# Modulation columns of a hybrid mLSTM block summed by VectorE instead of TensorE, with GpSimd residuals in four pieces

## The edit

VectorE takes over the sum over the 8 contraction parts of the 24 `late` and 8 `gate5` tiles: it multiplies the raw tile in place with silu(c), broadcast, and adds halves three times, into one 128 x 128 tile; TensorE sums only over partitions, with a vector of ones. These tiles have no `w_hi`, no `w_lo` and no entry in the PSUM ring, but keep their places in the raw ring, and the slots of the other tiles still go by the tile's number. The `gate5` tiles now stand in the heads, two behind the `v` tiles of each pair, and the `wo` tiles follow one another. Every GpSimd subtraction of weights is cut into four instructions of 128 x 256, in all stages. A few buffers share space (`h_tmp` is gone; the masks of the gate rows and the junk output of the squares lie in `gate5_sum`).

```diff
+LO_PART = 2
...
 def head_items():
 
     items = []
-    for g in range(H):
-        order = [("k", part) for part in range(PARTS["k"])]
-        if g % 2 == 0 and g:
-            order.append(("late_cols", 0))
-        order += [("late", 0), ("q", 0), ("o", 0), ("late", 1)]
-        if g % 2 == 0:
-            order += [("v", part) for part in range(PARTS["v"])]
-        items += [(kind, g, part) for kind, part in order + [("late", 2)]]
+    for g in range(0, H, 2):
+        for q in g, g + 1:
+            items += [("k", q, part) for part in range(PARTS["k"])]
+            if q == g and g:
+                items.append(("late_cols", g, 0))
+            items += [("late", q, 0), ("q", q, 0), ("o", q, 0), ("late", q, 1)]
+            if q == g:
+                items += [("v", q, part) for part in range(PARTS["v"])]
+                items += [("late", q, 2), ("gate5", q, 0), ("gate5", q + 1, 0)]
+            else:
+                items.append(("late", q, 2))
...
-BEHIND = 3
-WO_ITEMS = [("gate5", 0)] + [("wo", j) for j in range(BEHIND + 1)]
-WO_ITEMS += [(name, j) for q in range(BEHIND + 1, KT) for name, j in (("wo", q), ("gate5", q - BEHIND))]
-WO_ITEMS += [("gate5", j) for j in range(KT - BEHIND, KT)]
-BESIDE_NORM = 2
 COLS_AT = 1
 TAIL = {2: ("turn",), 3: ("outer",), 4: ("out0", "out1"), 5: ("norm",), 6: ("turn_h",)}
+
+
+WEIGHED = ("late", "gate5")
+
+
+def weighed_name(kind, g, part):
+
+    return (kind, g, part) if kind == "late" else (kind, g)
 
...
     for kind, g, part in HEAD_ITEMS:
-        if part == 0 or kind == "late":
-            add((kind, g, part) if kind == "late" else (kind, g), TILES.get(kind, 1), PARTS.get(kind, 1))
+        if kind in WEIGHED:
+            add(weighed_name(kind, g, part), entries=0)
+        elif part == 0:
+            add((kind, g), TILES.get(kind, 1), PARTS.get(kind, 1))
...
-BEFORE_CONV = [TILE["late", g, 1] for g in range(H)]
+WEIGHED_ITEMS = [item for item in HEAD_ITEMS if item[0] in WEIGHED]
+SUMMED = {TILE[weighed_name(*item)]: i for i, item in enumerate(WEIGHED_ITEMS)}
+HI_COUNT = [sum(q not in SUMMED for q in range(n + 1)) for n in range(N_ALL)]
 
...
-    if n in BEFORE_CONV or n == TILE["gate5", KT - 1]:
-        return False
+    if n in SUMMED:
+        return None
     if TILE["c", GATES_AT] <= n < TILE["mgm", 3]:
         return True
     return n == TILE["c", 0] or n > TILE["b", 0] and n % 2 == 0
...
-        cs_pair = keep_t("cs_pair", [P, KT, 4], F32R)
         add_pair = keep_t("add_pair", [4, 2])
-        mrow = keep_t("mrow", [4, 2 * LATE * P])
+        late_sum = keep_t("late_sum", [P, 2 * LATE, P])
+        gate5_sum = keep_t("gate5_sum", [P, KT, P])
...
+
+        def taken(n):
+
+            return (summed, SUMMED[n] + 1) if n in SUMMED else lo_done(n)
 
...
             def weights(n):
-                pe.wait_ge(hi_ready, n + 1)
+                pe.wait_ge(hi_ready, HI_COUNT[n])
                 pe.wait_ge(*lo_done(n))
...
@@ -497,9 +515,10 @@
 
                 e = ENTRY["late_cols", g]
                 need(pe, freed[e % RING], e // RING)
-                for entry in last_entries(ENTRY["late", q, part] for q in (g - 2, g - 1) for part in range(LATE)):
-                    pe.wait_ge(*drained(entry))
-                modulation_columns(("late_cols", g), mrow, 0, 2 * LATE)
+                pe.wait_ge(summed, SUMMED[TILE["late", g - 1, LATE - 1]] + 1)
+                for i in range(2 * LATE):
+                    ins = mm(ps[:, e % RING, i:i + 1], late_sum[:, i, :], ones[:, 0:1], start=True, stop=True)
+                ins.then_inc(full, 1)
...
-                elif kind == "late":
-                    modulation((kind, g, part), 0, 1)
                 elif kind == "late_cols":
                     late_columns(g)
-                else:
+                elif kind not in WEIGHED:
...
             pe.wait_ge(xw_in, 16)
-            for name, j in WO_ITEMS[:-BESIDE_NORM]:
-                if name == "gate5":
-                    modulation((name, j), 0, 1)
-                    continue
+            for j in range(KT):
                 if j < 2:
                     pe.wait_ge(h_ready, 2 * H)
                 else:
@@ -673,16 +687,13 @@
                     ins = nc.tensor.transpose(ps[:, B_T + j % 2, b * P:(b + 1) * P], x_win[:, b, j * P:(j + 1) * P],
                                               ident[:, :])
                 ins.then_inc(xw_turned, 1)
-                project((name, j), pair(mg_hi, mg_lo, slice(0, WIN)), WIN, each(mg_lo_ready) if j == 0 else None)
+                project(("wo", j), pair(mg_hi, mg_lo, slice(0, WIN)), WIN, each(mg_lo_ready) if j == 0 else None)
 
             def gate_row():
 
-                pe.wait_ge(select_ready, 1)
-                pe.wait_ge(gate_b_in, 16)
-                for e in last_entries(ENTRY["gate5", j] for j in range(KT)):
-                    pe.wait_ge(*drained(e))
+                pe.wait_ge(gate5_ready, 1)
                 for half in range(2):
-                    ins = mm(ps[:, B_T + half, :], select5[:, :], mrow5[:, half * 512:(half + 1) * 512],
+                    ins = mm(ps[:, B_T + half, :], ones[:, :], gate5_sum[:, 4 * half:4 * half + 4, :],
                              start=True, stop=True)
                 ins.then_inc(row5_full, 1)
 
@@ -701,13 +712,11 @@
             for b in range(NB):
                 ins = mm(ps[:, B_S, b:b + 1], sqsum[:, b * P:(b + 1) * P], ones[:, 0:1], start=True, stop=True)
             ins.then_inc(sum2_full, 1)
-            for item in WO_ITEMS[-BESIDE_NORM:]:
-                modulation(item, 0, 1)
+            pe.wait_ge(xres_ready, KT)
+            gate_row()
             pe.wait_ge(diag_ready, 1)
             mm(ps[:, B_G, 0:WIN], ones[:, :], diag[:, :, :], start=True, stop=True).then_inc(r2_spread, 1)
-            pe.wait_ge(xres_ready, KT)
             turn_x1()
-            gate_row()
...
             def hi_split(n):
 
-                if n >= N_ALL:
+                if n >= N_ALL or n in SUMMED:
                     return
                 act.wait_ge(*loaded(n))
                 before = n - (FS if n >= TILE["a", 0] else WS)
+                while before in SUMMED:
+                    before -= WS
                 if before >= (TILE["a", 0] if n >= TILE["a", 0] else 0):
                     act.wait_ge(*tile_done(before))
                 nc.scalar.copy(slots(n)[0], raw(n)).then_inc(hi_ready, 1)
@@ -776,7 +787,7 @@
...
                     nc.scalar.copy(q_raw[:, :, PADW - 1], src[:, RIGHT]).then_inc(freed[e % RING], 1)
-                elif kind == "late":
-                    act.wait_ge(full, e + 1)
-                    if g > 1:
-                        act.wait_ge(full, ENTRY["late_cols", g - g % 2] + 1)
-                    first = (g % 2 * LATE + part) * P
-                    nc.scalar.copy(mrow[:, first:first + P], ps[0:4, e % RING, 0:P]).then_inc(freed[e % RING], 1)
-                    if part == 1 + g % 2:
-                        tanhs(g)
+                elif kind == "late" and part == 1 + g % 2:
+                    tanhs(g)
...
                 hi_split(TILE["wm", j] + AHEAD)
                 merged_hi(j)
-            for name, j in WO_ITEMS:
-                if (name, j) != WO_ITEMS[-1]:
-                    hi_split(TILE[name, j] + AHEAD)
-                if name == "wo":
-                    act.wait_ge(xw_turned, j + 1)
-                    nc.scalar.copy(x1[:, j, :], ps[:, B_T + j % 2, 0:WIN]).then_inc(xres_ready, 1)
-                else:
-                    e = ENTRY[name, j]
-                    act.wait_ge(full, e + 1)
-                    nc.scalar.copy(mrow5[0:4, j * P:(j + 1) * P], ps[0:4, e % RING, 0:P]).then_inc(freed[e % RING], 1)
+            for j in range(KT):
+                if j < KT - 1:
+                    hi_split(TILE["wo", j] + AHEAD)
+                act.wait_ge(xw_turned, j + 1)
+                nc.scalar.copy(x1[:, j, :], ps[:, B_T + j % 2, 0:WIN]).then_inc(xres_ready, 1)
             hi_split(TILE["g", 0])
             for k in range(KT):
...
             def lo_split(n):
 
+                if n in SUMMED:
+                    weigh(n)
+                    return
                 if n >= N_ALL or LO_POOL[n]:
                     return
-                dve.wait_ge(hi_ready, n + 1)
+                dve.wait_ge(hi_ready, HI_COUNT[n])
                 vec.tensor_tensor(slots(n)[1], raw(n), slots(n)[0].bitcast(F32),
                                   ALU.subtract).then_inc(lo_ready[0], 1)
+
+            def weigh(n):
+
+                kind, g, part = WEIGHED_ITEMS[SUMMED[n]]
+                w = raw(n)
+                dve.wait_ge(*loaded(n))
+                chain.step(vec.tensor_tensor(w, w, cs[:, :, 0:1].broadcast_to([P, KT, P]), ALU.mult))
+                chain.step(vec.tensor_tensor(w[:, 0:4], w[:, 0:4], w[:, 4:8], ALU.add))
+                chain.step(vec.tensor_tensor(w[:, 0:2], w[:, 0:2], w[:, 2:4], ALU.add))
+                if kind == "gate5":
+                    dst = gate5_sum[:, g, :]
```

(91 more changed lines are left out.)

4 lines of the change are left out of this document (2 added, 2 removed).

## The program it belongs to

```python
mod_x = (silu(c) @ ada_w + ada_b).reshape(-1, 6, D)      # six vectors of 1024 for the latents
mod_c = (silu(c_ctx) @ ada_w + ada_b).reshape(6, D)      # the context uses only the first two
hx = rmsnorm(x, norm1_g) * (1 + mod_x[1]) + mod_x[0]
px = hx @ w_in                                           # q, k, v, gates, o, short convolution, merge gates
h  = bidirectional_mlstm(conv(q), conv(k), v, gates)     # 8 heads of 128, chunks of 128
y  = (sigmoid(mg_m) * (norm(h) * sigmoid(o) @ w_m_out) + sigmoid(mg_c) * shortconv(...)) @ w_o
x  = x + mod_x[2] * y
hx = rmsnorm(x, norm2_g) * (1 + mod_x[4]) + mod_x[3]
x  = x + mod_x[5] * ((gelu(conv2d(hx @ w_up_a)) * (hx @ w_up_g)) @ w_down)
return rmsnorm(x, final_g)
```

## The kernel as it stood

| what | value |
|---|---|
| median of 3 runs | 904.03 us (902.6 to 915.01) |
| profiled execution, its own time | 910.51 us |
| span of its slowest core (5) | 909.0 us; all cores 894.6 to 909.0 us |
| granted TensorE clock, cores | 0.920 to 0.950 |
| PE busy | 805.9 us (89%) |
| VectorE busy | 618.5 us (68%) |
| ScalarE busy | 371.2 us (41%) |
| GpSimd busy | 426.5 us (47%) |
| chain that ended last, by engine | DVE 36%, PE 35%, issue 17%, DMA 4%, ACT 4%, POOL 2% |

### Profiler output for the unedited kernel

The page is one execution under the profiler, slowest core; times in us unless marked ns, Lnnn a source line. Parts: engine busy times, 40 slices in busy tenths (PEclk is TensorE's granted clock), DMA queues, the critical chain, the costliest instruction groups (busy, mean ns, idle before and its releaser), DMA issues.

```text
span 909.0 us, 17835 instructions; the slowest of 8 cores (894.6 to 909.0 us)
## 1 busy us (share of the span) xinstructions
PE 805.9 (89%) x5996; PEld 760.2 (84%) x5996; DVE 618.5 (68%) x960; ACT 371.2 (41%) x660; POOL 426.5 (47%) x241
## 2 busy tenths in 40 slices
PE   4688898588999999799889998799898977999996
PEld 4678897587999898798789997798898876999995
DVE  3589847899154376814974366814956888899996
ACT  4566434232323233322432233322443444666663
POOL 1046565576632342414542342414623536788874
PEclk9879998867888889999999999999998998999999
DMA  8973333343465234532464434542437457688870
GB/s 239 288 264 122 118 109 101 133 139 116 122 135 45 72 104 51 126 25 70 137 99 56 77 104 54 127 25 71 132 125 205 152 189 242 210 278 273 256 239 24
DMA packets 34824, 123.97 MB, mean 136 GB/s; under 512 B 4544, under 2 KB 4704, under 8 KB 34736
## 3 DMA queue, kind: packets, MB, share of 16 engines
q1 hardware_dynamic: 32480, 116.63, 39.2%
q0 software_dynamic: 2256, 6.20, 10.0%
HBM read 122.26 MB, written 0.56 MB: 135 GB/s over the span
## 4 chain that ended last, share of the span: by engine, by line
DVE 36%; PE 35%; issue 17%; DMA 4%; ACT 4%; POOL 2%; DVEq 1%; SPq 0%; ACTq 0%; POOLq 0%
PE ps L445 9%; PE ps L446 9%; PE ps L447 9%; PE ps L599 4%; DMA w_raw<-in_wts 3%; DVE f_lo L1058 3%; DVE k_t L1182 3%; DVE k_t L1183 2%; DVE k_raw L1344 2%; DVE cv_a L1486 2%; ACT w_hi L774 2%; DVE g_b L1136 1%; DVE w_lo L1058 1%; DVE q_t L1368 1%; DVE k_t L1185 1%
## 5 line engine op out<-in xcount | busy, mean ns | idle before, releaser
L1564 POOL TENSOR_TENSOR w_lo<-w_raw,w_hi 128x1024 fp32r<-128x1024 f32 x99 | 258.4, 2621 | 261.6 <-ACT w_hi L774 261.3
L445 PE MATMUL ps<-h_hi,w_hi 128*128 128x256 f32 (+2 forms) x664 | 217.0, 327 | 9.1 <-POOL w_lo L1564 6.6
L446 PE MATMUL ps<-h_lo,w_hi 128*128 128x256 f32 (+2 forms) x664 | 211.7, 319 | 0.0
L447 PE MATMUL ps<-h_hi,w_lo 128*128 128x256 f32 (+2 forms) x664 | 211.5, 319 | 0.0
L774 ACT CAST w_hi<-w_raw 128x1024 fp32r<-128x1024 f32 x145 | 150.7, 1045 | 65.8 <-PE ps L447 34.9
L445 PEld LDWEIGHTS ps<-h_hi,w_hi 128*128 128x128 f32 x664 | 134.5, 203 | 16.8 <-issue 10.4
L447 PEld LDWEIGHTS ps<-h_hi,w_lo 128*128 128x128 f32 x664 | 134.4, 202 | 6.4
L446 PEld LDWEIGHTS ps<-h_lo,w_hi 128*128 128x128 f32 x664 | 134.5, 203 | 6.0
L1058 DVE TENSOR_TENSOR w_lo<-w_raw,w_hi 128x1024 fp32r<-128x1024 f32 x46 | 62.1, 1352 | 56.9 <-ACT w_hi L774 55.2
L445 PE MATMUL ps<-w_hi,h_hi 128*128 128x256 f32 x320 | 94.7, 296 | 0.5
L446 PE MATMUL ps<-w_lo,h_hi 128*128 128x256 f32 x320 | 94.0, 294 | 0.0
(11 more groups left out here) (275 smaller groups left out, 1857.1 us busy)
## 6 DMA issues: line engine op xcount, KB each, us to landing
w_raw<-in_wts SPq DMA_DIRECT2D x179, 512.0 KB, 4.3
f_raw<-in_wts SPq DMA_DIRECT2D x32, 512.0 KB, 5.3
x_in<-in_x SPq DMA_DIRECT2D x4, 512.0 KB, 9.1
x_in<-in_x SPq DMA_DIRECT2D x1, 2048.0 KB, 16.9
m_bc<-m_rows POOLq DMA_DIRECT2D x16, 128.0 KB, 8.3
a_bc<-a_rows POOLq DMA_DIRECT2D x16, 128.0 KB, 10.3
x_in<-in_ctx SPq DMA_DIRECT2D x1, 1024.0 KB, 5.8
x_win<-in_x POOLq DMA_DIRECT2D x1, 1024.0 KB, 8.3
```

The lines of the kernel that those rows point to most:

```text
L445: mm(dst, s_hi, m_hi, start=first, stop=False)
L446: mm(dst, s_hi, m_lo, start=False, stop=False)
L447: return mm(dst, s_lo, m_hi, start=False, stop=last)
L1564: gp.tensor_tensor(slots(n)[1], raw(n), slots(n)[0].bitcast(F32), ALU.subtract).then_inc(lo_ready[1], 1)
```

## Measured

New time over old: 1.052, so slower.

The changed kernel takes 950.18 us (948.6 to 950.57) against 903.32 us for the kernel before in the same job: 1.052 times as long, 95% interval 1.050 to 1.055. I had forecast 890 us.

A forecast was written before the change was run, and what follows sets the result against it. TensorE was taken to bound the heads. From 904 us: 36 gained on TensorE, 16 and 6 lost in look-ahead, 6 lost through the raw ring, 6 gained by the pieces, giving 890 us, range 868 to 915.

The forecast's parts named there:

- TensorE bounds the heads: In the heads TensorE, busy 368 of 390 us, is the bound; taking late and gate5 tiles from it gains 36 us together.
- waits for the column sums: TensorE waits 9.0 us for the column sums; 3 us of that were counted as gained, within the 36 us.
- The look-ahead: Heavy tiles were rounded during late tiles; losing this costs 16 us at four k tiles behind v, 6 us behind odd heads.
- VectorE's weighing: 32 tiles at 2.5 us leave VectorE nearly full between v stages, and the raw ring waits for it: 6 us lost.
- The 288 us that I gave VectorE in the heads: VectorE's forecast busy time in the heads, 288 of some 370 us: no bound on average.
- The pieces on GpSimd: Shorter GpSimd instructions cut VectorE's waits, at the 128x256 operation (2.24 us on average) and in the feed-forward part: 6 us gained.
- The strongest way to the other side: VectorE bounds between v stages, holding back q and o loads; late residuals cost 10 us more per pair: about 930 us.

## Review

### Why the prediction was wrong

The changed kernel is 5.2% slower (950.2 against 903.3 us; 95% interval 5.0 to 5.5%); 890 us, 1.5% faster, was forecast. **The main cause is the order of the work around the summed tiles in the heads; VectorE's added time is a smaller part that overlaps with it.** The heads grew from 380.2 to 442.4 us on the profiled core: TensorE's idle time there rose from 21.6 to 96.1 us. Two faults of order make most of it. (1) The k tile that follows the v tiles of a pair is rounded only when v is over: its `w_hi` slot is that of the second v tile, and the tiles between are not TensorE's any more. With slots counted over the tiles that TensorE still multiplies and that k tile rounded beside v, the kernel took 912.3 us, 38 less. (2) `late_sum` is one buffer: VectorE stands three times for 6 to 7 us until TensorE has read the old sums, and everything behind it in its program is late. With a spare buffer for that one tile it took 929.9 us, 20 less. With both it took 891.0 us, 59 less, and 1.6% less than the kernel before (interval of the ratio 0.9781 to 0.9904). That gain is not owed to the sums on VectorE: the kernel before with nothing but the GpSimd pieces took 872.8 us, 18 less still. With whole residuals on both sides the sums on VectorE cost 44 us (948.3 against 904.1). In no such pair of runs did they pay.

Point by point:

- *TensorE bounds the heads and a late tile costs it only 1.05 us, 36 us in all for late and gate5 tiles.* No run tests that price by itself. TensorE no longer bounded the heads: it was idle 96 of 442 us. Its busy time there fell by 12 us only (358.6 to 346.3, and by 5 against a core with 351.5), where I had 24 tiles stand for 25 us. The granted clock of that stretch fell from 0.94 (0.97 on that other core) to 0.88; with both repairs the same work took TensorE 333.4 us at 0.94, so the stops cost some 13 us of busy time beyond their length. I had no term for the clock. Of the 9.0 us of waits for the column sums I counted 3 as gained; 7.5 were (1.5 left), but with the pieces alone they had shrunk to 2.0 already.
- *The look-ahead costs 22 us: 4 us at each of four k tiles behind v, and 2 us from an odd head to the next.* This is the step that failed, in size. The mechanism was right, and each wait was about twice as long: 7.7 to 7.8 us behind v, 4.1 us behind an odd head, 43 us in place of 22. Another 13 us of waits for `w_lo`, ahead of the first v product of each pair (5.6 us once, then 2.2 to 2.5), I had not counted; in all they are 56.1 us. I had priced GpSimd's residual at the 2.7 us of one instruction. In four pieces it took 4 x 0.97 us on average, and 6.0 us behind v, where it ran beside VectorE's two operations on 128x1290; with whole residuals that wait was 4.6 to 4.8 us, near to my 4.
- *VectorE's weighing costs 6 us through the raw ring.* This is the step that failed in kind. I read the totals of busy time and not the wait that the diff puts ahead of the last add (on the read of the old column sums). That wait cost VectorE 20.3 us in three stops, and TensorE waited 34.7 us for `h_tok`, three times 11.3 to 11.7 us, against 4.6 us before; with the spare buffer 14.2 us of it stayed. Also the weighing took 1.39 + 0.79 + 0.47 + 0.35 = 3.0 us instead of 2.5. With all but its last add left out (the sums are then not computed) the kernel took 919.3 us, 31 less; TensorE then waited 8.7 us for `h_tok`, although VectorE still stood 35.2 us for the old sums. So that wait comes of the stop and of the added time together. The 288 us that I gave VectorE in the heads were 243.
- *The pieces on GpSimd gain 6 us.* Right in direction for the kernel before, and far too small: they alone bring it from 904.1 to 872.8 us. The reason given, that a VectorE operation waits for a whole GpSimd instruction, is borne out by the traces: a 128x256 operation of the short convolution took 2.40 us beside whole residuals, 0.70 us beside pieces, and the one that I had named, 2.24 us on average, took 0.76. But in the feed-forward part, where I had also counted a gain, they cost 9 us (120.3 to 129 us). In the changed kernel they gain nothing: with whole residuals it took 948.3 us. The 14 us that they win ahead of the heads they lose in them, where the residual stands on TensorE's path, and most of the 8 us behind the heads goes in the feed-forward part.
- *The strongest way to the other side, VectorE's weighing holds back the loads and the pieces make residuals late, about 930 us.* That is the side on which it came out, 20 us further, and I gave it 14%. Late residuals in pieces were a part of it: with whole ones the waits for `w_lo` in the heads fell from 56.1 to 31.0 us, though the kernel was no faster. VectorE as the bound was not: it was busy 243 of 442 us. It was blocked, which a busy share doesn't show.

Of the 77 us between the changed kernel (950.2 us) and the kernel before with the pieces alone (872.8 us), 59 are shown. The other 18 us lie in the heads (373.0 against 354.7 us) and their cause is not shown: with both repairs TensorE still waits 25 us for `w_lo` and 14.5 us for `h_tok` in the heads. VectorE's added time and the place of the gate5 tiles are the candidates, and neither was tried on top of the repairs.

The Trainium skill, "SBUF — State Buffer", section "SBUF: two separate sides", says that GpSimd and VectorE (in a two-port mode, or with two inputs in SBUF while GpSimd reads SBUF) share a port pair under an exclusive lock that is held for a whole instruction. The 2.40 and 0.70 us agree with it; the 5.91 us in the last section, beside eight instructions, are more than the length of one. The Trainium skill, "TensorE: Matmul & The Clock Gate", section "What's actually happening", has the array's clock at one of two levels by how busy it has been; the trace agrees, by the two spacings of matmuls in the last section.

### What to carry to other kernels

A cheap tile on the bounding engine can be worth more than its time: it is the time in which the next tile is prepared, so when it goes, count slots, ring places and look-ahead again, over the tiles that still need them. Before work moves to an engine with room in its busy share, look for every wait that comes with it: one blocked instruction delays all behind it in program order (here 20.3 us of VectorE's stops; without them TensorE's waits for `h_tok` fell by 20.5 us and the kernel's time by 20). And measure bundled edits apart: a 31 us gain lay hidden in a change that lost 47.

### What the runs showed of the hardware

A short stop of TensorE costs more than its length. Behind the wait of 7.78 us in the changed kernel the granted clock was 0.58 over the next 4 us, and 1.00 after that (window, length, busy us with instructions of PE, PEld, DVE, ACT, POOL, then clock, DMA share, GB/s):

```profile
404.60:412.40 7.80, 0.03 (x1) 0.06 (x1) 6.89 (x5) 3.21 (x4) 6.25 (x5) 0.78 0.00 0
412.40:416.40 4.00, 4.00 (x11) 3.18 (x12) 0.56 (x1) 0.00 (x0) 4.00 (x6) 0.58 0.72 244
416.40:420.40 4.00, 4.00 (x21) 3.35 (x20) 0.00 (x0) 0.55 (x1) 1.46 (x3) 1.00 0.77 227
```

With 1.2 and 2.4 GHz as the two levels, 0.58 is mostly the lower one. Matmuls of one shape (128x512) show both: they started 0.43 us apart up to 415.5 us and 0.23 us apart later. From 412.37 to 416.08 us nine of them started, which at 0.23 us each is 2.1 instead of 3.7 us: an estimate of 1.6 us lost beyond the wait.

Pieces do not always let the other engine in. Here a VectorE operation on 128x256, 0.48 us when free, lasted through a run of eight pieces, two whole tiles:

```profile
352.43 5.91 DVE L1202 SCALAR_TENSOR_TENSOR k_t<-kc_raw,par,k_t 128x256 f32<-128x256 f32 x1
352.54 5.52 POOL L1581 TENSOR_TENSOR w_lo<-w_raw,w_hi 128x256 fp32r<-128x256 f32 x8
```

In the heads of the changed kernel three of the seven such operations took 5.9 to 6.1 us and the other four 0.48 to 0.77; with the spare buffer for the late sums, where VectorE comes to them earlier, all seven took 0.48 to 0.76. Why VectorE's operation ends between pieces in some places (0.70 us above) and not here, no run tells.
